# PSUM banks of a chunked scan's back half dealt out anew, and the carried-state products issued behind the first block of decays

## What was changed

Five of the thirteen fills of the back half keep their bank and eight get another, and the list's order is altered to match. `yo0` and `yo1` are taken out of `tokens` on TensorE into a function of their own, `carried`, which is called after `decays(t, 0)`; the wait for the state and the release of `cv` go with them. The orders of the other engines are as they were.

```diff
         back_fills = Fills(sem, "ssd_back", [
-            ("xs0", 4), ("xs1", 5), ("bc", 6), ("yo0", 7), ("yo1", 4), ("G0", 5), ("G1", 6),
-            ("yd0", 7), ("G2", 5), ("G3", 6), ("yd1", 4), ("st0", 5), ("st1", 6)])
+            ("xs0", 4), ("xs1", 5), ("bc", 4), ("G0", 5), ("yo0", 7), ("yo1", 6), ("G1", 7),
+            ("yd0", 4), ("G2", 6), ("G3", 7), ("yd1", 5), ("st0", 7), ("st1", 6)])
...
                 ins.then_inc(full, 1)
 
+            def carried(t):
+
                 pe.wait_ge(state_ready.sem, state_ready.last(t))
                 for g in range(SSD_G):
                     out, full = begin(f"yo{g}", t)
...
                 if back:
                     tokens(t)
                     decays(t, 0)
+                    carried(t)
                 if front:
                     pe.wait_ge(hT_in.sem, hT_in.this(u))
                     project("x0", u)
```

## What the kernel has to compute

```python
cs = jnp.cumsum(a, axis=-1)
ldec = jnp.exp(jnp.where(causal, cs[..., :, None] - cs[..., None, :], -jnp.inf))
cb = jnp.einsum('bclgn,bcsgn->bcgls', Cc, Bc)
y_diag = jnp.einsum('bcgjls,bcsgjp->bclgjp', cb[:, :, :, None] * ldec, xdt)
decay_to_end = jnp.exp(cs[..., -1:] - cs)
chunk_states = jnp.einsum('bclgn,bcgjl,bclgjp->bcgjpn', Bc, decay_to_end, xdt)
...
h_final, prev = lax.scan(step, h0, (chunk_states, chunk_decay))   # h = dec * h + st
y_off = jnp.einsum('bclgn,bcgjpn,bcgjl->bclgjp', Cc, prev, jnp.exp(cs))
y = y_diag + y_off
```

## Baseline

| | before |
|---|---|
| median of 3 runs | 4440.74 us |
| the profiled execution's own time | 4443.82 us |
| its span in the profile | 4442.0 us |
| TensorE matmul (PE) busy | 3836.0 us, 86% |
| VectorE (DVE) busy | 2496.3 us, 56% |
| ScalarE (ACT) busy | 1308.7 us, 29% |
| projections of the scan stage (PE L1062) | 295.8 us busy, 21.5 us idle before them |

### Profiler output for the unedited kernel

One profiled execution on the slowest core, in us unless ns is written; L12 is line 12 of the kernel. 1 busy time (PEld: TensorE's weight loads), 2 busy tenths in 40 slices (PEclk: granted clock), 3 DMA queues, 4 the chain that ended last, 5 costly groups with the idle time before them and its releaser, 6 DMA issues.

```text
span 4442.0 us, 41911 instructions
## 1 busy us (share of the span) xinstructions
PE 3836.0 (86%) x11597; PEld 1976.8 (45%) x11597; DVE 2496.3 (56%) x5472; ACT 1308.7 (29%) x3879; POOL 1353.9 (30%) x1243
## 2 busy tenths in 40 slices
PE   8998789896888699998889999889999888877776
PEld 4555244553452345543445543345554344433332
DVE  2333256653412577654577754587755468766664
ACT  2333023331010132342233342233324233333332
POOL 0000033330000233443433434433344333334443
PEclk9997799997897899999999999999999999999999
DMA  6000000003604599999999999999999999999997
GB/s 211 29 28 33 33 15 19 19 9 122 266 15 165 231 418 418 419 418 421 420 402 405 418 420 420 421 394 410 412 420 412 421 419 400 418 418 397 419 421 298
DMA packets 227231, 1316.62 MB, mean 296 GB/s; under 512 B 27225, under 2 KB 43518, under 8 KB 93345
## 3 DMA queue, kind: packets, MB, share of 16 engines
q0 software_dynamic: 148608, 1082.20, 58.9%
q1 hardware_dynamic: 77272, 232.15, 14.0%
q10 hardware_dynamic: 1152, 0.00, 0.0%
HBM read 1283.65 MB, written 32.68 MB: 296 GB/s over the span
## 4 chain that ended last, share of the span: by engine, by line
DMA 26%; PE 26%; DVE 7%; issue 3%; ACT 2%; DVEq 1%; ACTq 0%; POOL 0%; POOLq 0%
DMA ex_ring<-in_expert_uv,ex_idx 25%; PE psum L2758 17%; DVE ex_ring L3143 4%; PE psum L2787 4%; PE psum L2736 3%; ACT ex_diag L2939 1%; PE psum L2806 1%; PE psum L2831 0%; ACT ex_weight L2934 0%; DMA ex_ring<-in_expert_uv,ex_idxT 0%; PE psum L2848 0%; POOL ex_ring L2678 0%; DMA pair_p<-scratch_mixed 0%; DVE ex_top_at L3038 0%; ACT ex_dots L2930 0%
## 5 line engine op out<-in xcount | busy, mean ns | idle before, releaser
L2758 PE MATMUL psum<-ex_ring,ex_diag 128*128 128x512 f32 x4096 | 1919.8, 613 | 332.1 <-ACT ex_diag L2939 308.9
L3143 DVE CUSTOM_DVE_ANT_0 ex_ring<-ex_ring,ex_x_rows 128x1024 f32<-128x1024 f32 x1024 | 1250.4, 1226 | 825.1 <-DMA ex_ring<-in_expert_uv,ex_idx 752.6
L2678 POOL DMA_INDIRECT ex_ring<-in_expert_uv,ex_idx x1024 | 1137.1, 1110 | 1754.8 <-PE psum L2758 1556.4
L2758 PEld LDWEIGHTS psum<-ex_ring,ex_diag 128*128 128x128 f32 x4096 | 772.6, 195 | 1303.1 <-issue 850.9
L2930 ACT ACTIVATE ex_dots<-ex_dots 128x2 f32<-128x2 f32 x512 | 104.1, 203 | 1790.5 <-DVEq L3146 1790.0
L2939 ACT ACTIVATE ex_diag<-ident,ex_weight 128x128 f32<-128x128 f32 x1024 | 355.0, 394 | 36.9 <-issue 1.7
L1062 PE MATMUL psum<-w_zx,ssd_hT 128*128 128x512 f32 (+1 forms) x768 | 295.8, 542 | 21.5 <-DMA ssd_hT<-scratch_hT 20.8
L2736 PE MATMUL psum<-ex_xT,ex_chunk 128*128 128x256 f32 (+1 forms) x1280 | 278.2, 362 | 4.2 <-ACT ex_sub L2915 2.9
L2736 PEld LDWEIGHTS psum<-ex_xT,ex_chunk 128*128 128x128 f32 x1280 | 230.3, 192 | 98.3 <-issue 77.4
L2934 ACT ACTIVATE ex_weight<-ex_gates,ex_dots 128x1 f32<-128x1 f32 x1024 | 245.8, 287 | 36.2 <-issue 1.1
L1062 PEld LDWEIGHTS psum<-w_zx,ssd_hT 128*128 128x128 f32 x768 | 137.6, 193 | 176.3 <-issue 154.6
(11 more groups left out here) (455 smaller groups left out, 3708.6 us busy)
## 6 DMA issues: line engine op xcount, KB each, us to landing
ex_chunk<-in_route_wq SPq DMA_DIRECT2D x80, 512.0 KB, 7.9
ex_chunk<-in_w_out SPq DMA_DIRECT2D x48, 512.0 KB, 9.5
ex_ring<-in_expert_uv,ex_idx POOLq DMA_INDIRECT x1024, 20.3
ex_chunk<-in_read_wq SPq DMA_DIRECT2D x24, 512.0 KB, 8.0
ex_chunk<-in_w_mo SPq DMA_DIRECT2D x24, 512.0 KB, 7.9
w_zx<-in_w_in SPq DMA_DIRECT2D x1, 10304.0 KB, 35.6
w_out<-in_w_out SPq DMA_DIRECT2D x2, 4096.0 KB
w_out<-in_cache_mem_k SPq DMA_DIRECT2D x8, 1024.0 KB, 13.3
```

The source lines that it names most:

```text
L2678: nc.gpsimd.indirect_dma_start(out=ring[:, n % RING, :], out_offset=None, in_=io["expert_uv"], in_offset=bass.IndirectOffsetOnAxis(ap=idx[ ...
L2758: ins = nc.tensor.matmul(psum[c][:], diag[:, q % 3, s, :], ring[:, n % RING, D + c * BANK:D + (c + 1) * BANK], start=(n % SLOTS == 0), sto ...
L3143: nc.vector.tensor_tensor_reduce(ring[:, n % RING, 0:D], ring[:, n % RING, 0:D], x_rows[:, tile % 3, :], 1.0, 0.0, ALU.mult, ALU.add, dots ...
```

## Expected

One loop through projections, taps, gated rows and ScalarE's late copy of xs0 and xs1 was taken to bound the scan's seven full turns; 2 us more in each, 14 us, gave 4454 us, range 4446 to 4464.

## On the chip

Change in run time: +0.45%.

| | before | after |
|---|---|---|
| median of 6 runs each | 4437.18 us (4431.56 to 4442.08) | 4463.04 us (4452.12 to 4468.36) |
| ratio after to before | | 1.0045, 95% interval 1.0033 to 1.0057 |
| span of the profiled execution | 4442.0 us | 4462.4 us |
| scan stage, from the first chunk's sums (L1075) to the turning of the last state (L1177, after L1180) | 456.57 us (569.14 to 1025.71) | 476.31 us (568.89 to 1045.20) |

The kernel is slower by 0.45%, about 20 us. The ratio is the one on record; the quotient of the two medians is larger, 1.0058, or 25.9 us. The scan stage alone is longer by 19.74 us, of the 20.4 us between the two spans; what follows it takes as long as before, within 1 us.

The account below looks back on a forecast made before the run.

Parts of the forecast that it names:

- the wait for the state, the largest of TensorE's in these turns: Scan stage, TensorE: xs1 waits for the carried state to leave bank 5, 18.3 us in six waits; claimed beside the loop.
- nothing behind absorbs the delay: After the scan turns: the stages follow one another, so the 14 us lost there stay in the whole time.
- each turn loses about 2 us, seven times, so 14 us: Seven full scan turns: bc, G0, yo0 and yo1 all wait for ScalarE's copy of xs0, delaying the next projections.
- sums of 1.4, 2.4 and over 3 us: Loss per turn: 1.4 against the turn shown, 2.4 against the faster turn, over 3 with both carried products slow.
- the slow pace: Case in which both carried products run at 2.08 us each, as seen at 696.28; over 3 us lost a turn.
- The forecast's own sum of 4.74 against 3.30 us: TensorE from ScalarE's copy to the projections: bc, G0, two carried products and drain 4.74 us, instead of 3.30 before.
- the last turn has slack: Last scan turn, which has no next projections: claimed to have slack, so the loss is counted in seven turns only.
- The rival: The state wait is the true gate, the copy moves forward, 18.3 us come off: 4423 us; faster by over 0.2%, 0.06.

## Looking back

### Why the prediction was right, and where its sum was short

The forecast was 4454 us, range 4446 to 4464, slower with a chance of 0.74. The measured median is 4463.04 us; the ratio to before is 1.0045 (1.0033 to 1.0057). The way and the mechanism were forecast; that the number lies inside the range is partly luck. Three of the six executions took more than 4464 us, each of the seven full turns lost more than the forecast put in, and the last turn gave back 3.59 us that it did not have.

The main cause: the change moved work of TensorE from a pause that cost nothing to a stretch that the next chunk's projections wait for, between ScalarE's copies of the chunk's tokens (`xs0`, `xs1`) out of PSUM and the next chunk's projections. `bc` now shares a bank with `xs0`, `G0` shares one with `xs1`, and both carried products are issued behind `G0`. From the start of the copies to the projections a turn took 3.59 us before and 6.84 us after, as the mean of seven turns. That adds 22.75 us; the rest of those turns adds 0.58 us, the last turn is 3.59 us shorter, and together they are the 19.74 us by which the scan stage grew. With `bc` and `G0` alone put back into the pause, by other banks and in the changed order, the stage was only 3.74 us longer than before and the kernel took 4445.05 us against 4442.67.

Point by point:

- **That the wait for the state, the largest of TensorE's in these turns, was beside the loop: right.** The change removed all 18.3 us of it, and the kernel became slower. In its place stood 37.3 us of waits for ScalarE's copy. From the start of the projections to the next copy it took 57.1 us before and 57.2 us after, and in the third turn ScalarE began it 5.20 us after VectorE had handed over the chunk's gated rows, in both kernels; nothing that the change freed let it come earlier.
- **That nothing behind absorbs the delay: right.** The scan stage grew by 19.74 us and the span by 20.4 us.
- **That each turn loses about 2 us, seven times, so 14 us: the step that was too small.** It was 3.25 us a turn. The forecast chose 2 us between sums of 1.4, 2.4 and over 3 us. The first two put in `G0` with 0.98 us and the two carried products with 2.24 us, taken from rows in which TensorE had its full clock again. After the change they ran behind a pause of 5.4 to 5.7 us in five of the seven turns, and for the most part at the lower level of the clock (1.2 GHz of 2.4): in the third turn `G0` took 1.71 us at a granted clock of 0.50 and the products 3.31 us at 0.57. The forecast had named the slow pace as a case of over 3 us a turn, and did not take it as the likeliest.
- **Of the loss, work moved and clock are separate amounts.** In turns two to seven the stretch grew from 21.59 to 41.41 us, by 19.8. With products that nobody reads put into the pause it was 18.77 us in the kernel before and 27.00 us in the changed one; the clock then stood at 1.00 in all these turns but one, in the kernel before, which ran at 0.76 and took about 0.7 us longer than the others. So 27.00 - 18.77 = 8.2 us is the work moved, 1.4 us a turn, and the other 11.6 us are the clock, (41.41 - 27.00) - (21.59 - 18.77); both to within that 0.7 us. The forecast's own sum of 4.74 against 3.30 us gives 1.4 us too, but partly by luck: its 4.74 has `bc` at the slow pace (1.28 us, 0.72 at the full clock), its 3.30 has one carried product at the slow pace (2.08 us, 1.12 at the full clock), and the two nearly cancel.
- **That the last turn has slack, and so adds nothing: it did more, it gave time back.** From the start of the last projections to the turning of the final state it took 83.73 us before and 80.14 us after. The windows views of that turn, first before, then after, show the clock (the number ahead of the last two):

```profile
1010.00:1013.00 3.00, 2.77 (x14) 2.61 (x14) 0.24 (x1) 1.77 (x5) 0.00 (x0) 0.50 0.00 0
```

```profile
1032.00:1036.00 4.00, 3.15 (x25) 2.73 (x24) 1.12 (x2) 2.70 (x9) 0.00 (x0) 1.00 0.00 0
```

Its short decay and scan products ran at 0.50 before and at 1.00 after. That the clock accounts for the 3.59 us, and why it stood higher there after the change, was not tried.

- **The rival, that the state was the true gate and 4423 us would come: wrong.** The copy did not move forward when the wait went. And a kernel that kept the wait for the state in six turns (16.7 us), but had `bc` and `G0` in the pause, had a scan stage 16.0 us shorter (19.74 - 3.74) than the changed one, which has no such wait.

Each half of the change alone costs most of the loss in the scan stage, 13.61 and 17.38 us of the 19.74. With the new order and the old banks the kernel took 4458.97 us against 4442.67: `G0` then waits for the copy of `xs1`, and `yo0` behind it. With the new banks and the old order it took 4456.85 us against 4442.67. The two halves don't add up, since each puts `G0` and both carried products behind the copies, and the second `bc` as well.

The Trainium skill says, on the page "TensorE: Matmul & The Clock Gate" (section "What's actually happening"), that a throttled clock is the default state and that activity releases the throttle. This case's traces agree: 0.50 behind a pause of 5.49 us, 1.00 behind the same pause filled with products.

### What to carry to other kernels

Before a wait is removed, look for the wait that comes behind it in the same engine's list: if that one ends at a time that doesn't move, the first wait hides free work, and the change must be judged by what it leaves to be done after the second. When PSUM banks are dealt anew, ask for each fill who reads the fill before it and when; a fill that lies behind a late reader takes all that the engine issues after it along. And price what comes behind a pause at the pace that the trace shows behind pauses, not at that of the busy stretches.

### What was not expected of the hardware

Work that nobody reads made the changed kernel faster. Five products a turn, 4.46 us of TensorE time, kept the granted clock at 1.00 through the work behind the pause and took 2.4 us from a turn; the scan stage was 6.47 us longer than before in place of 19.74, and the changed kernel went from 1.0045 of before to 1.0016.

The clock behind similar pauses differed from turn to turn. After the change a pause of 5.49 us was followed by two carried products of 3.31 us, and one of 5.43 us in the next turn by the same two in 1.88 us, the clock being 1.00 again from the products on. The timeline of that next turn:

```profile
767.02 0.69 PE L1085 MATMUL psum<-ident,ssd_cv 128*128 128x128 f32 x2 [5.43 <-ACT ssd_xs L1188]
...
769.91 1.88 PE L1095 MATMUL psum<-ssd_state,ssd_cv 128*128 128x512 f32 x4
```

and the windows view from those products on:

```profile
769.90:772.10 2.20, 1.90 (x6) 0.59 (x4) 1.91 (x2) 0.00 (x0) 0.60 (x1) 1.00 0.00 0
```

One turn is therefore a poor measure of such a stretch: after the change it ranged from 5.76 to 7.37 us over seven turns.
